# SiLU of q and g by Exp, Ln and Exp on ScalarE in place of VectorE's reciprocals

## The edit

In place of (1 + e) and its reciprocal, with e = Exp(-x), the sigmoid is computed as Exp(-Ln(e + 1)): ScalarE makes Exp, then Ln with a bias of one, then Exp with scale -1. GpSimd's addition of one becomes a clamp of e at 1e38. On VectorE both reciprocals go, and g is gated behind the second of the five merges, no longer behind the fifth. On ScalarE the two passes for g stand behind the first of the four Exp of the decays, and the splitting of weight unit 12 moves from ahead of the first key copy to behind it. On GpSimd the clamp of g and the low part of the key weights stand ahead of the loads of the pads and the spread of the rotary keys.

```diff
# scalar
+            def sigmoid(z, log, done):
+
+                act.activation(z[:], z[:], ACT.Ln, bias=ones[win, 0:1]).then_inc(S(log), 1)
+                act.wait_ge(*step(log, 1))
+                act.activation(z[:], z[:], ACT.Exp, scale=-1.0).then_inc(S(done), 1)
...
             act.activation(z_q[:], bank[1][win, :], ACT.Exp, scale=r_neg).then_inc(S("q_exp"), 1)
+            act.wait_ge(*step("q_exp_held", 1))
+            sigmoid(z_q, "q_log", "q_sigmoid")
             act.wait_ge(*step("s_step", 1))
...
             for b in range(BLOCKS):
                 act.wait_ge(*step("decay_mm", b + 1))
-                act.activation(lf[:, b, :], bank[DECAY_BANKS[b]][:], ACT.Exp).then_inc(S("decay_exp"), 1)
+                act.activation(lf[:, b, :], bank[DECAY_BANKS[b]][:], ACT.Exp).then_inc(S("decay_rest" if b else "decay_exp"), 1)
+                if b == 0:
+                    act.wait_ge(*step("g_exp_held", 1))
+                    sigmoid(z_g, "g_log", "g_sigmoid")
...
-            highs(13)
             for j in range(HEADS // 2):
+                if j == 1:
+                    highs(13)
# gpsimd
             pool.wait_ge(*step("q_exp", 1))
-            pool.tensor_scalar(z_q[:], z_q[:], 1.0, None, ALU.add).then_inc(S("q_exp_added"), 1)
+            pool.tensor_scalar(z_q[:], z_q[:], EXP_TOP, None, ALU.min).then_inc(S("q_exp_held"), 1)
+            pool.wait_ge(*step("g_exp", 1))
+            pool.tensor_scalar(z_g[:], z_g[:], EXP_TOP, None, ALU.min).then_inc(S("g_exp_held"), 1)
+            pool.wait_ge(*step("wk_high", 1))
+            pool.tensor_tensor(wk_lo[:], w_ukv[:, :, 0:HEADS * NOPE], wk_hi[:], ALU.subtract).then_inc(S("wk_low"), 1)
             pool.wait_ge(*step("unit_used", TU0["g"] + 2))
             for at, name in ((k_t[NOPE + ROPE:NOPE + ROPE + 1, :, :], "key_pad"), (q_t[NOPE + ROPE:NOPE + ROPE + 1, :, :], "query_pad")):
                 pool.dma_start(at, dram[name]).then_inc(S("pads_loaded"), 16)
             pool.wait_ge(*step("pe_kept", 1))
             pool.dma_start(k_t[NOPE:NOPE + ROPE, 1:HEADS, :], k_t[NOPE:NOPE + ROPE, 0:1, :].to_broadcast([ROPE, HEADS - 1, SEQ])) \
                 .then_inc(S("pe_spread"), 16)
-            pool.wait_ge(*step("g_exp", 1))
-            pool.tensor_scalar(z_g[:], z_g[:], 1.0, None, ALU.add).then_inc(S("g_exp_added"), 1)
-            pool.wait_ge(*step("wk_high", 1))
-            pool.tensor_tensor(wk_lo[:], w_ukv[:, :, 0:HEADS * NOPE], wk_hi[:], ALU.subtract).then_inc(S("wk_low"), 1)
# vector
-            dve.wait_ge(*step("q_exp_added", 1))
-            dve.reciprocal(z_q[:], z_q[:]).then_inc(S("q_sigmoid"), 1)
             dve.wait_ge(*step("q_sigmoid", 1))
             dve.scalar_tensor_tensor(z_q[:], bank[1][win, :], r_col[win, 4:5], z_q[:], op0=ALU.mult, op1=ALU.mult).then_inc(S("q_gated"), 1)
...
             for n in range(ROUNDS + 1):
...
-            dve.wait_ge(*step("g_exp_added", 1))
-            dve.reciprocal(z_g[:], z_g[:]).then_inc(S("g_sigmoid"), 1)
-            dve.wait_ge(*step("g_sigmoid", 1))
-            dve.scalar_tensor_tensor(z_g[:], bank[4][win, :], r_col[win, 4:5], z_g[:], op0=ALU.mult, op1=ALU.mult).then_inc(S("g_gated"), 1)
+                if n == 1:
+                    dve.wait_ge(*step("g_sigmoid", 1))
+                    dve.scalar_tensor_tensor(z_g[:], bank[4][win, :], r_col[win, 4:5], z_g[:], op0=ALU.mult, op1=ALU.mult).then_inc(S("g_gated"), 1)
```

More of the change, by code:

```diff
@@ L39 @@
 NEG = -1e30
+EXP_TOP = 1e38
 UNIT = 8 * P
@@ L247 @@
         ("r_log", 2), ("r_factor", 1), ("kv_kept", 5), ("cq_kept", 1), ("lat_log", 2), ("lat_factor", 1), ("bounds_exp", 1), ("f_kept", 5), ("log_f", 2),
-        ("log_high", 1), ("kt_hi_kept", CC), ("q_exp", 1), ("s_weighed", 1), ("pe_kept", 1), ("g_exp", 1), ("wk_high", 1),
-        ("decay_exp", BLOCKS), ("span_exp", BH), ("wv_high", 1), ("even_kept", HEADS // 2), ("kd_exp", 1), ("state_kept", 1),
+        ("log_high", 1), ("kt_hi_kept", CC), ("q_exp", 1), ("q_log", 1), ("q_sigmoid", 1), ("s_weighed", 1), ("pe_kept", 1), ("g_exp", 1), ("wk_high", 1),
+        ("decay_exp", 1), ("g_log", 1), ("g_sigmoid", 1), ("decay_rest", BLOCKS - 1), ("span_exp", BH), ("wv_high", 1), ("even_kept", HEADS // 2), ("kd_exp", 1), ("state_kept", 1),
         ("o_squared", 1), ("o_log", 1), ("o_factor", 1), ("g_t_kept", 1)),
@@ L253 @@
         ("q_kept", 2), ("q_rope_step", 4), ("q_ready", 2), ("bound_rest", 5), ("rows_kept", 2), ("lat_kept", 1), ("q_s_ready", 2), ("own_k_ready", 1), ("self_max", 1),
-        ("log_masked", 1), ("top_step", 1), ("top_row", GROUPS), ("log_low", 1), ("s_step", 1), ("kt_lo_kept", CC), ("sum_step", 2), ("q_sigmoid", 1), ("q_gated", 1), ("inv_step", 2), ("o_merged", ROUNDS + 1),
-        ("g_sigmoid", 1), ("g_gated", 1), ("keys_decayed", BLOCKS), ("lat_t_kept", 1), ("q_t_kept", 2), ("odd_kept", HEADS // 2), ("v_kept", BLOCKS), ("decay_kept", 1), ("qe_ready", 2), ("ke_ready", NCH),
+        ("log_masked", 1), ("top_step", 1), ("top_row", GROUPS), ("log_low", 1), ("s_step", 1), ("kt_lo_kept", CC), ("sum_step", 2), ("q_gated", 1), ("inv_step", 2), ("o_merged", 2), ("g_gated", 1), ("o_merged_rest", ROUNDS - 1),
+         ("keys_decayed", BLOCKS), ("lat_t_kept", 1), ("q_t_kept", 2), ("odd_kept", HEADS // 2), ("v_kept", BLOCKS), ("decay_kept", 1), ("qe_ready", 2), ("ke_ready", NCH),
         ("att_kept", NCH), ("state_step", 2 * BH), ("sample_kept", 1), ("o_normed", 1), ("o_gated", 1)),
@@ L717, in round_values, with merged, decayed @@
             return bank[6 + r // 2][:, r % 2 * KV_LORA:(r % 2 + 1) * KV_LORA]
+        def merged(n):
+            return step("o_merged", n) if n <= 2 else step("o_merged_rest", n - 2)
+        def decayed(n):
+            return step("decay_exp", n) if n == 1 else step("decay_rest", n - 1)
         own_value = bank[0][0:CG, KV_LORA:2 * KV_LORA]
@@ L1555, in _ @@
                 if n:
-                    dve.wait_ge(*step("o_merged", n))
+                    dve.wait_ge(*merged(n))
                     dve.scalar_tensor_tensor(o_sum[rows, :], part, weight, o_sum[rows, :], op0=ALU.mult, op1=ALU.add).then_inc(S("o_merged"), 1)
@@ L1559, in _ @@
                     dve.tensor_scalar(o_sum[:], part, weight, None, ALU.mult).then_inc(S("o_merged"), 1)
-            dve.wait_ge(*step("g_exp_added", 1))
-            dve.reciprocal(z_g[:], z_g[:]).then_inc(S("g_sigmoid"), 1)
-            dve.wait_ge(*step("g_sigmoid", 1))
-            dve.scalar_tensor_tensor(z_g[:], bank[4][win, :], r_col[win, 4:5], z_g[:], op0=ALU.mult, op1=ALU.mult).then_inc(S("g_gated"), 1)
+                if n == 1:
+                    dve.wait_ge(*step("g_sigmoid", 1))
+                    dve.scalar_tensor_tensor(z_g[:], bank[4][win, :], r_col[win, 4:5], z_g[:], op0=ALU.mult, op1=ALU.mult).then_inc(S("g_gated"), 1)
             for b in range(BLOCKS):
-                dve.wait_ge(*step("decay_exp", b + 1))
+                dve.wait_ge(*decayed(b + 1))
                 dve.tensor_tensor(kk[:, b, :], kk[:, b, :], lf[:, b, :], ALU.mult).then_inc(S("keys_decayed"), 1)
@@ L2116, in _ @@
             for h in range(BH):
-                wait(*(("decay_exp", 1), ("decay_exp", 2), ("g_gated", 1), ("decay_exp", 3))[h])
+                pe.wait_ge(*(decayed(1), decayed(2), step("g_gated", 1), decayed(3))[h])
                 mm(bank[SPAN_BANKS[h]][:, 0:SPANS], lf_w[:, h * DK:(h + 1) * DK], const("spans", SPANS, win), start=True, stop=True).then_inc(S("span_mm"), 1)
@@ L2121, in _ @@
             for j in range(HEADS // 2):
-                wait(*(("decay_exp", 4), ("o_merged", ROUNDS + 1), ("o_merged", ROUNDS + 1), ("lat_t_kept", 1))[j])
+                pe.wait_ge(*(decayed(4), merged(ROUNDS + 1), merged(ROUNDS + 1), step("lat_t_kept", 1))[j])
                 for c in range(CC):
@@ L2129, in _ @@
                 if j == 0:
-                    wait("o_merged", ROUNDS + 1)
+                    pe.wait_ge(*merged(ROUNDS + 1))
                     for c in range(CC):
```

## The program it belongs to

```python
def hgrn2(q_raw, f_raw, i_raw, g_raw, lb, g_out, s0):
    q = jax.nn.silu(q_raw.astype(f32)) * B_DK ** -0.5
    f = lb + (1.0 - lb) * jax.nn.sigmoid(f_raw.astype(f32))
    k = 1.0 - f
    logf = jnp.log(f)
    ...
    o = o * lax.rsqrt(jnp.mean(o * o, axis=-1, keepdims=True) + RMS_EPS) * g_out.astype(f32)
    gate = jax.nn.silu(g_raw.astype(f32)).reshape(b, L, B_HEADS, B_DV)
    return (o * gate).reshape(b, L, B_HEADS * B_DV).astype(q_raw.dtype), s_fin
```

## Where the time went without the edit

| | |
|---|---|
| Time before, median of 3 runs | 921.57 us (920.83 to 925.13) |
| Profiled execution, its own time | 922.03 us |
| Its span, slowest core | 920.5 us (cores: 912.6 to 920.5) |
| PE busy | 875.0 us (95%) |
| DVE busy | 685.7 us (74%) |
| ACT busy | 513.2 us (56%) |
| POOL busy | 63.9 us (7%) |
| Chain that ended last | PE 76%, DMA 10%, DVE 6%, issue 4%, ACT 3% |
| HBM read | 188.02 MB |

### One profiled run, no edit

One profiled execution on the slowest core, in us unless ns is written; L12 is line 12 of the kernel. 1 busy time (PEld: TensorE's weight loads), 2 busy tenths in 40 slices (PEclk: granted clock), 3 DMA queues, 4 the chain that ended last, 5 costly groups with the idle time before them and its releaser, 6 DMA issues.

```text
span 920.5 us, 15891 instructions; the slowest of 8 cores (912.6 to 920.5 us)
## 1 busy us (share of the span) xinstructions
PE 875.0 (95%) x5694; PEld 696.8 (76%) x5694; DVE 685.7 (74%) x796; ACT 513.2 (56%) x614; POOL 63.9 (7%) x64
## 2 busy tenths in 40 slices
PE   5999999999999999999989798999999999989996
PEld 5999999999999999977765575567566766546673
DVE  5789995457999766556427575888989898979875
ACT  6655553124555543552315265877687778768663
POOL 0000000000000000342433110000000000100000
PEclk9999999999999999999989798999999999999998
DMA  8414342532435192484458257999999999999992
GB/s 242 139 46 115 93 98 88 134 96 69 106 102 125 40 249 75 145 277 140 151 177 265 90 184 239 311 340 345 337 327 343 342 339 333 343 339 334 336 339 83
DMA packets 34975, 190.41 MB, mean 207 GB/s; under 512 B 4626, under 2 KB 4684, under 8 KB 18386
## 3 DMA queue, kind: packets, MB, share of 16 engines
q1 hardware_dynamic: 24018, 121.57, 43.3%
q10 hardware_dynamic: 7200, 52.43, 16.6%
q0 software_dynamic: 3680, 15.38, 5.5%
HBM read 188.02 MB, written 0.89 MB: 205 GB/s over the span
## 4 chain that ended last, share of the span: by engine, by line
PE 76%; DMA 10%; DVE 6%; issue 4%; ACT 3%; DVEq 0%; POOL 0%; SPq 0%; ACTq 0%; POOLq 0%
PE banks L693 12%; PE banks L695 11%; PE banks L694 11%; DMA sb_t_raw<-in_w_t 8%; PE banks L1854 6%; PE banks L1856 6%; PE banks L1855 6%; PE banks L521 6%; PE banks L523 6%; PE banks L522 6%; DVE sb_t_lo L660 2%; DMA sb_pg_x<-in_cache,sb_page_row 1%; DMA sb_x<-in_x 1%; ACT sb_t_hi L651 1%; PE banks L2037 1%
## 5 line engine op out<-in xcount | busy, mean ns | idle before, releaser
L660 DVE TENSOR_TENSOR sb_t_lo<-sb_t_raw,sb_t_hi 128x2048 fp32r<-128x2048 f32 (+2 forms) x131 | 293.2, 2263 | 24.6 <-ACT sb_t_hi L651 24.3
L651 ACT ACTIVATE sb_t_hi<-sb_t_raw 128x2048 fp32r<-128x2048 f32 (+2 forms) x131 | 246.4, 1897 | 75.5 <-DMA sb_t_raw<-in_w_t 42.3
L693 PE MATMUL banks<-sb_t_hi,sb_x_hi 128*67 128x512 f32 (+1 forms) x336 | 127.4, 379 | 3.8 <-DVE sb_t_lo L660 3.1
L695 PE MATMUL banks<-sb_t_hi,sb_x_lo 128*67 128x512 f32 (+1 forms) x336 | 126.7, 377 | 0.0
L694 PE MATMUL banks<-sb_t_lo,sb_x_hi 128*67 128x512 f32 (+1 forms) x336 | 126.6, 377 | 0.0
L523 PE MATMUL banks<-sb_a_hi,sb_w_lo 128*128 128x258 f32 x352 | 99.8, 283 | 0.0
L521 PE MATMUL banks<-sb_a_hi,sb_w_hi 128*128 128x258 f32 x352 | 99.5, 283 | 0.2 <-DVE sb_a_lo L1302 0.2
L522 PE MATMUL banks<-sb_a_lo,sb_w_hi 128*128 128x258 f32 x352 | 99.4, 282 | 0.0
L1854 PE MATMUL banks<-sb_sum_hi,sb_w_hi 128*128 128x258 f32 x288 | 82.1, 285 | 3.8 <-DVE sb_gate L1318 2.2
L1855 PE MATMUL banks<-sb_sum_lo,sb_w_hi 128*128 128x258 f32 x288 | 81.5, 283 | 0.0
L1856 PE MATMUL banks<-sb_sum_hi,sb_w_lo 128*128 128x258 f32 x288 | 81.4, 283 | 0.0
(11 more groups left out here) (411 smaller groups left out, 1886.2 us busy)
## 6 DMA issues: line engine op xcount, KB each, us to landing
sb_t_raw<-in_w_t SPq DMA_DIRECT2D x77, 1024.0 KB, 17.4
sb_t_raw<-in_w_t ACTq DMA_DIRECT2D x50, 1024.0 KB, 23.7
sb_w_raw<-in_w_group SPq DMA_DIRECT2D x36, 512.0 KB, 4.9
sb_raw<-in_w SPq DMA_DIRECT2D x16, 384.0 KB, 4.0
sb_raw<-in_w SPq DMA_DIRECT2D x16, 320.0 KB, 5.4
sb_raw<-in_w SPq DMA_DIRECT2D x8, 512.0 KB, 6.7
sb_x<-in_x SPq DMA_DIRECT2D x4, 516.0 KB, 10.4
sb_t_raw<-in_w_t SPq DMA_DIRECT2D x2, 768.0 KB, 8.7
```

Of the source, the lines that this page charges most:

```text
L651: nc.scalar.activation(t_hi[HI_SLOT[n]][:, 0:chunks * width], t_raw[RAW_SLOT[n]][:, 0:chunks * width], ACT.Copy).then_inc(S("unit_hi"), 1)
L660: nc.vector.tensor_tensor(t_lo[RAW_SLOT[n]][:, 0:chunks * width], t_raw[RAW_SLOT[n]][:, 0:chunks * width], t_hi[HI_SLOT[n]][:, 0:chunks * ...
L693: nc.tensor.matmul(out, token_hi(k), wh, start=first and i == 0, stop=False)
L695: mm = nc.tensor.matmul(out, token_lo(k), wh, start=False, stop=last and i == len(parts) - 1)
```

## Measured

Faster: a run takes 1.0% less time than it did.

| | before | after |
|---|---|---|
| Median of 6 runs | 921.95 us | 915.25 us |
| Lowest run | 920.83 us | 908.62 us |
| Ratio to before | | 0.9898 (95% interval 0.9877 to 0.9920) |
| Profiled execution, its own time | 922.03 us | 914.09 us |
| Its span, slowest core | 920.5 us | 912.5 us |

The kernel became faster by 1.0%, about 9.4 us (0.0102 x 921.95). By the ratio it takes about 912.5 us. Some executions, here and in the experiments, showed one half of the cores at a lower clock: the ratios leave them out and the medians do not, the profile of the kernel with TensorE kept busy is of such an execution, and on the chip of the last two runs all executions were, always with cores 4 to 7, so that there cores 0 to 3 are compared.

A forecast was written before the change was run, and what follows sets the result against it. VectorE was taken to set the pace at the change, with TensorE waiting behind it. Gains of 6.7 + 1.7 + 3.9 = 12.3 us, less about 1 us for ScalarE and GpSimd's clamps, gave 910 us, range 905 to 916.

The forecast's parts named there:

- Both reciprocals stand on the chain, and 6.7 us of them go: On VectorE, the reciprocals of q (3.36 us) and g (3.34 us) leave the chain of waits that ends last: 6.7 us.
- The gated g gains 1.7 us by standing ahead of three merges: On VectorE, the gated g no longer waits for the last three merges: another 1.7 us.
- ScalarE's four passes and GpSimd's clamps take back about 1 us: Four ScalarE passes, about 0.7 us each, delay the decays' Exp; with GpSimd's clamps they cost about 1 us.
- The clock stays up and gives back 3.9 us: TensorE's granted clock, 0.50 from 515 to 520 us and 0.86 over the next ten, stays up: 3.9 us returned.
- TensorE's wait shrinks from almost 7 us to one or two, and its clock stays up: TensorE's wait behind VectorE shrinks from almost 7 us to one or two, and its clock is expected to stay up.
- The gain reaches the end: The weight stream bounding the last 300 us starts from buffers this stage frees, so it starts earlier by the whole gain.
- The way to no gain that was named: Pads and rotary-key spread issue some 5 us later; TensorE waits, its clock falls, 11 of 12 us are lost: about 921 us.

The follow-up runs named there:

- the last two runs: On another chip, the new sigmoids in the old order and the whole change, each measured again: medians 938.63 and 936.15 us, kernel before 947.19 us.
- the second profile of the whole change: The changed kernel, unaltered, measured again on another chip beside the kernel before: median 936.15 us against 947.19 us, no ratio.

## Afterwards

### Why the prediction was right, and where it missed

The forecast was 910 us with a range of 905 to 916, and the median was 915.25 us, just inside; the ratio of 0.9898 is a gain of 9.4 us against the 11 to 12 that were forecast. The main cause of the gain is the removal of VectorE's two reciprocals (3.36 and 3.34 us), which stood on the path that TensorE waited for; it shortened TensorE's wait so far that its clock no longer fell on most cores. With the new sigmoids alone, in the old order, the stage from Exp of q on ScalarE to the decay product, which TensorE does behind the keys, took 20.8 us in the mean of eight cores, against 29.7 before and 19.7 with the whole change; with the new order alone it took 26.3. The steps of the forecast, one by one:

- Both reciprocals stand on the chain, and 6.7 us of them go: right. With the sigmoids replaced and the order kept, Exp of q to the gating of g (VectorE's product of g with its sigmoid) took 11.7 us in place of 18.3, 6.6 us less. The scaling of the sample's weights between them also became shorter, from 1.84 us in the mean to 0.69, but VectorE now waited for results of TensorE (1.42 us on core 1), which about takes that back.
- The gated g gains 1.7 us by standing ahead of three merges: too large beside the new sigmoids. With the order changed as well the same stretch took 10.7 us, another 1.0 less. ScalarE's sigmoid of g comes so late (on core 3 VectorE waited 0.88 us for it) that the merges ahead cost less than their length. With the reciprocals left in, the order gave 2.5 us there and 0.25% of the kernel.
- ScalarE's four passes and GpSimd's clamps take back about 1 us: of the right size as far as it was seen. The passes took 0.72 and 0.63 us, and with the sigmoids alone TensorE waited 0.6 to 0.7 us for ScalarE's Exp of the decays on every core.
- The clock stays up and gives back 3.9 us: that the clock's fall costs time was right, the size was read from the one core where it was largest. From the gating of g to the decay product core 1 took 13.0 us before, the mean of the cores was 11.4, and at full clock it is 8.5 or less: 2.9 us. Of these the change got 2.4. Filling the wait with idle matmuls in the kernel before gave 3.1 us in this stretch and 0.44% of the kernel (interval 0.30 to 0.59%), so this part is shown by itself.
- TensorE's wait shrinks from almost 7 us to one or two, and its clock stays up: on no core did both hold. On six cores TensorE did not wait for the gated g at all and the clock stayed at 1.00; on cores 0 and 4 it waited 1.05 and 1.47 us, which is the wait that was forecast, and the clock fell, to 0.81 and 0.55 in the window from 510 to 515 us. What the forecast did not see is VectorE's product of 128 x 5 elements: it took 2.63 and 3.04 us there, ending with GpSimd's subtraction for the key weights, against 0.23 us on the others.
- The gain reaches the end: right. Behind the decay product the cores took 395.1 us in place of 396.8. No step forecast these further 1.7 us: the mean span of the cores fell by 11.4 us, and that this comes so close to the forecast sum is in part luck. The kernel is timed by its slowest core, and that fell by 8.0 us in the profile, from core 1 at 920.5 to core 0 at 912.5. Core 0 was one of the two long cores and also reached the stage late, Exp of q at 495.4 us, where the latest before was 494.0. With the product moved to ScalarE no core was long (18.3 to 19.4 us), and the kernel took 909.3 to 909.8 us, ratio 0.9859 (0.9835 to 0.9882).
- The way to no gain that was named, pads and the spread of the rotary keys landing late: it did not happen. On core 3 their issue came at 505.5 us and on, and on every core the first score product began 2.2 to 2.3 us behind the start of the decay product, as before.

The Trainium skill ("SBUF — State Buffer", section "Who interferes with whom") says that VectorE in a 2-port mode, which `tensor_scalar` can enter, and GpSimd exclude each other for a whole instruction, and that the one that starts first keeps the other waiting. The long cases agree in the main: in 28 readings, among them all eight cores before and the two after, the product took 0.38 to 3.88 us, and in each it ended 0.02 to 0.05 us after GpSimd's subtraction. On the four long cores with the new sigmoids it had begun beside GpSimd's clamp and was held through the subtraction too, so for longer than one instruction. The short ones agree only in part: with the new sigmoids in the old order the product began 0.09 or 0.10 us ahead of GpSimd's clamp, but with the whole change it began 0.74 to 0.77 us after the clamp's recorded start and still took 0.23 us, and there the measurement stands. That the exclusion is the mechanism is a reading of the ends that coincide and of that page; that the product makes cores long is shown by its timeline on the four long cores. Without the product on VectorE no core was long in one profile of eight, but neither was any in the second profile of the whole change, and how much the move to ScalarE gives the kernel stays open.

### What to carry to other kernels

A long instruction on the path is worth its own length and also what TensorE's clock loses in the wait that it causes; read both on several cores, not on the slowest alone. Filling the wait with idle matmuls prices the clock by itself. A wait that is forecast to shrink and not to vanish can still cost the clock: here 1.05 and 1.47 us did, where 0.7 us did not. A tiny VectorE instruction on the path beside long GpSimd instructions can take as long as they do: where its timeline row ends with theirs, try it on ScalarE.

### What was not expected of the hardware

The same VectorE instruction, 128 x 5, took either 0.23 us or 2.6 to 3.9 us in the kernels with the new sigmoids, and what parted the two was about a tenth of a microsecond. With the whole change it was short on the 14 cores where it began 0.74 to 0.77 us after the recorded start of GpSimd's clamp, and long on the two where it began 0.85 and 1.30 us after it. In the old order it was short on the 14 cores where it began 0.09 or 0.10 us ahead of the clamp, and long on the two where it began 0.02 and 0.13 us after it. In the long cases it did not end with the clamp but with the subtraction behind it. GpSimd's recorded starts are rough, and why a start 0.75 us into the clamp is still in time was not tried. And a reciprocal of 67 x 512 on VectorE (3.35 us) takes 4.5 times as long as a product of the same shape (0.75 us), while two ScalarE passes over it take 0.72 and 0.63 us.
